# HGRN scores of the three largest levels written to place as blocks, with reordered joints between the layers

## The diff under test

- `scores` writes the products of levels 64, 32 and 16 straight into the place that they have in the triangle, one block each (1, 2 and 4 small matmuls for a tile instead of 1, 2 and 2 that yield whole columns); `pick` copies that 128x128 area at once and picks four levels instead of six. TensorE clears the area once instead of GpSimd clearing `am`. The last head's scores use banks 0 and 1 of PSUM instead of 2 and 3.
- The two `ada` halves of the HGRN output gate (`A_HOUT`) are loaded and multiplied during the HGRN input projection instead of after the head loop.
- At four joints (`normed_begin`, `normed_end`, `joint`) the residual of tile 1 is put between the halves of tile 0's work, one of its additions moves to GpSimd (`tile_added`), and weight splits move around them. The transposes of tile 1 stand three matmuls earlier among the products of tile 0. Fills (`keep`) change from 14 and 4 to 8 and 6 at the HGRN input and from 10 and 4 to 10 and 6 at the NSA input.
- In NSA, two of four saves of the transposed keys move from ScalarE to VectorE, the compression's hidden product moves from bank 4 to bank 6, and its transposes one step later; the output projection transposes the next tile 0 before its last matmuls.

```diff
+HIN_ADA = {1: {0: 0, 1: 1, 2: 2}, 2: {0: 3, 1: 4}, 3: {0: 5, 1: 6, 2: 7}, 4: {0: 8, 1: 9}}
...
-                    if t and s < 2:
-                        ada_block(A_HIN + t - 1, s)
+                    if s in HIN_ADA.get(t, ()):
+                        n = HIN_ADA[t][s]
+                        ada_block(A_HIN + n // 2, n % 2)
...
             sp.wait_ge(r_c, HH)
-            for half in range(2):
-                ada_block(A_HOUT, half)
             mlp2(0, Q_F2A, 0, (a["ada_w_2"][2], A_F2A, A_F2A - M_L2), first=True)
...
+            def tile_added(k):
+
+                pool.wait_ge(h_gate, k - 1)
+                gp.tensor_tensor(res[:, 1, 0:512], res[:, 1, 0:512], y[:, 1, 0:512], ALU.add).then_inc(p_add, 1)
...
-            gp.memset(am[0], 0.0)
-            gp.memset(am[1], 0.0).then_inc(pool_set, 1)
...
-            norms(3)
+            norm(3, 0)
+            tile_added(2)
+            norm(3, 1)
...
             norm_square(2, 0)
             post(1, 1)
-            norm_high(2, 0)
+            norm_high(2, 0, stop=2)
+            norm_square(2, 1)
+            norm_high(2, 0, start=2)
+            norm_high(2, 1)
             split(2, Q_HIN)
-            norm_square(2, 1)
-            norm_high(2, 1)
...
             norm_square(4, 0)
+            norm_square(4, 1)
             norm_high(4, 0)
-            split(2, Q_NQ)
-            norm_square(4, 1)
             act.wait_ge(nsa_in, 16)
             sc.copy(wgh[:, :, 0:48], wgs).then_inc(k_["wgh"], 1)
             norm_high(4, 1)
+            split(2, Q_NQ)
             split(3, Q_NQ)
...
+            def normed_begin(k, j):
+
+                affine_pair(k, j, 0, 0)
+                affine_pair(k, j, 0, 1)
+                low(k, 0, 0)
+
+            def normed_end(k, j, begun=1):
+
+                if begun == 1:
+                    low(k, 0, 1)
+                affine_pair(k, j, 0, 2)
+                affine_pair(k, j, 0, 3)
+                low(k, 0, 2)
+                low(k, 0, 3)
+
...
+            def gated_first(k):
+
+                gated_half(k, 1, 0, done=h_gate)
...
             residual(1, 0)
             norm_scale(2, 0)
-            normed_tile(2, 2, 0)
-            residual(1, 1)
+            gained(1, 1)
+            normed_begin(2, 2)
+            post_added(1, 1)
+            normed_end(2, 2)
             norm_scale(2, 1)
             normed_tile(2, 2, 1)
...
             def pick(h):
 
-                x, s2 = am[h % 2][:, 0:2, :], psum[:, 2:4, :]
+                x, s2 = am[h % 2][:, 0:2, :], psum[:, score_bank(h):score_bank(h) + 2, :]
                 v.wait_ge(r_s, 2 * h + 2)
                 wait(v, r_o, h - 1)
-                chain(ve.tensor_copy(x[0:64, :, 64:128], s2[0:64, :, 0:64]))
-                for l, m in enumerate(LEVELS[1:]):
-                    src = s2[:, :, 64 + 64 * l:128 + 64 * l].rearrange("p i (j r) -> p i j r", r=m)
-                    chain(ve.copy_predicated(second(x, m), MK[:, l, :].rearrange("p (j r) -> p j r", r=m).unsqueeze(1)
+                chain(ve.tensor_copy(x, s2[:, :, 0:P]))
+                for l, m in enumerate(LEVELS):
+                    if m >= 16:
+                        continue
+                    src = s2[:, :, 64 * l - 64:64 * l].rearrange("p i (j r) -> p i j r", r=m)
+                    chain(ve.copy_predicated(second(x, m), MK[:, l - 1, :].rearrange("p (j r) -> p j r", r=m).unsqueeze(1)
                                              .to_broadcast([P, 2, 64 // m, m]), src))
...
-            def up_starts(q0, k, j, m=None):
-                residual(j - 1, 0)
-                if m is not None:
-                    split_one(q0, 0)
-                    norm_scale(j, 0)
-                    gated_half(j - 1, 1, 0)
-                else:
-                    gated_half(j - 1, 1, 0)
-                    norm_scale(j, 0)
-                normed_tile(k, j, 0)
-                if m is not None:
-                    split_one(q0, 1)
-                added(1, 0, 1)
+            def joint(k, j):
+
+                normed_begin(k, j)
                 gated_half(j - 1, 1, 1)
+                low(k, 0, 1)
+                v.wait_ge(p_add, j - 2)
                 added(1, 1, 2).then_inc(p_res, 1)
+                normed_end(k, j, 2)
                 norm_scale(j, 1)
                 normed_tile(k, j, 1)
-            up_starts(Q_F2A, 3, 3, A_HOUT)
+
+            residual(2, 0)
+            split_one(Q_F2A, 0)
+            split_one(Q_F2A, 1)
+            norm_scale(3, 0)
+            gated_first(2)
+            joint(3, 3)
 
             def mlp2(t, q0, hb, gb, m=None, first=False, nxt=2048, last=False, end=False):
                 if m is not None and end:
...
             residual(3, 0)
-            for f in range(2):
-                gated_half(3, 1, f)
+            gated_first(3)
+            gated_half(3, 1, 1)
             norm_scale(4, 0)
-            normed_tile(4, 4, 0)
-            added(1).then_inc(p_res, 1)
-            split(2, Q_NQ)
+            v.wait_ge(p_add, 2)
+            added(1, 1, 2).then_inc(p_res, 1)
+            normed_begin(4, 4)
+            normed_end(4, 4)
             norm_scale(4, 1)
...
+            for b in range(2, 4):
+                v.wait_ge(k_["kT"], b + 1)
+                ve.tensor_copy(nkT.rearrange("p b h t -> p (b h) t")[:, 2 * b:2 * b + 2, :],
+                               psum[:, 4 + b, :].rearrange("p (k t) -> p k t", k=2)).then_inc(k_["kTd"], 1)
...
             mods(3, VR["ffn2"] + 8, M_END)
             split(0, Q_F2B)
+            residual(4, 0)
             split(1, Q_F2B)
-            up_starts(Q_F2B, 6, 5)
+            norm_scale(5, 0)
+            gated_first(4)
+            joint(6, 5)
...
-                    if turns is not None and k == 2:
+                    if turns is not None and k == 1:
...
-                keep(4, 6)
+                keep(6, 6)
...
+                elif second is not None:
+                    part(0, 1)
+                    second()
+                    part(0, 0)
                 else:
                     part(0, 0)
-                    if second is not None:
-                        second()
                     part(0, 1)
...
-            project_tiles(Q_HIN, 2, 2, 14)
+            project_tiles(Q_HIN, 2, 2, 8)
...
+            def clear_scores(h):
+
+                for i in range(TT):
+                    mm(psum[:, score_bank(h) + i, 0:P], zrow[0:1, 0:P], zrow[0:1, 0:P])
+
+            clear_scores(0)
+
             def scores(n):
 
                 h, i = n // 2, n % 2
                 pe.wait_ge(r_z, n + 1)
                 pe.wait_ge(r_k, n + 1)
-                wait(pe, r_am, h)
+                wait(pe, r_am, min(h, HH - 2))
                 kT = qkTh[h % 2][:, 1, i * P:(i + 1) * P]
+                dst = psum[:, score_bank(h) + i, :]
                 for l, m in enumerate(LEVELS):
-                    for z in range(2 if l else 1):
-                        ins = mm(psum[64 * z:64 * z + 64, 2 + i, 64 * l:64 * l + 64], (ke[i][:, l, :] if m > 1 else kT)[:, 64 * z:64 * z + 64],
-                                 second(qe[i][h % 2][:, l, :], m))
+                    kx, qx = (ke[i][:, l, :] if m > 1 else kT), qe[i][h % 2][:, l, :]
+                    if m >= 16:
+                        for u in range(0, P, 2 * m):
+                            mm(dst[u:u + m, u + m:u + 2 * m], kx[:, u:u + m], qx[:, u + m:u + 2 * m])
+                    else:
+                        for z in (0, 64):
+                            ins = mm(dst[z:z + 64, 64 * l - 64:64 * l], kx[:, z:z + 64], second(qx, m))
                 ins.then_inc(r_s, 1)
 
...
+                    clear_scores(h)
...
-                    pe.wait_ge(k_["kTs"], 4)
-                elif u == 2:
-                    pe.wait_ge(k_["hidst"], 1)
+                    pe.wait_ge(k_["kTs"], 2)
+                    pe.wait_ge(k_["kTd"], 2)
...
-            accumulate(Q_NOUT, 2, late=late_ob, early_high=True)
-            norm(5, 0)
+            accumulate(Q_NOUT, 2, late=late_ob, next_norm=5, early_high=True)
```

More of the change, by code:

```diff
@@ L312, in build @@
         gate_row = sem("gate_row")
+        h_gate, p_add = sem("h_gate"), sem("p_add")
         a_qk, a_qks, a_s, a_m, a_e, a_pt, a_pts, a_o, a_os = [sem("a_" + s) for s in ("qk", "qks", "s", "m", "e", "pt", "pts", "o", "os")]
@@ L324, in build @@
         k_ = {n: sem("k_" + n) for n in ("even", "evens", "wgh", "wgl", "flat", "hid", "hidst", "hidT", "hids", "kc", "kcs", "sq", "rs", "kcd", "kct", "kcts",
-                                         "vb", "vbs", "krope", "kT", "kTs", "g", "gts", "gT", "gs", "gm", "qsq", "ksq", "qT", "qTs", "qr0", "qr1", "qrT", "qrTs",
+                                         "vb", "vbs", "krope", "kT", "kTs", "g", "gts", "gT", "gs", "gm", "qsq", "ksq", "qT", "qTs", "kTd", "qr0", "qr1", "qrT", "qrTs",
                                          "cs", "cm", "ce", "cp", "cT", "cTs", "co", "cos", "tables", "clear", "free", "mask")}
@@ L338, in build, with score_bank @@
         UNITS = 2 * NH // 2
```

(71 more changed lines are left out.)

## The computation

```python
q = silu(q); log_f = log_sigmoid(f); k = -expm1(log_f)
# per chunk and head: G = cumsum(log_f)
diff = G[:, :, :, None, :] - G[:, :, None, :, :]
decay = where(causal, exp(where(causal, diff, 0.0)), 0.0)
attn = einsum('bhtk,bhsk,bhtsk->bhts', q_, k_, decay)
o = einsum('bhtk,bhkv->bhtv', q_ * exp(G), state) + einsum('bhts,bhsv->bhtv', attn, v_)
...
o = rms_norm(o, out_norm) * silu(g)
x = x + gate * (o @ w_out)
h = rms_norm(x, norm_ffn) * (1 + scale) + shift     # the next layer's input
```

## Baseline

| what | value |
|---|---|
| median of three runs | 1047.74 us |
| the profiled execution, its own time | 1047.76 us |
| its span in the trace | 1046.0 us |
| TensorE matmul busy (PE) | 996.8 us, 95% |
| VectorE busy (DVE) | 741.3 us, 71% |
| ScalarE busy (ACT) | 513.0 us, 49% |
| GpSimd busy (POOL) | 127.3 us, 12% |
| chain that ended last | PE 81%, DVE 10%, ACT 3%, DMA 2%, issue 2% |

### Its profile

The page is one execution under the profiler, slowest core; times in us unless marked ns, Lnnn a source line. Parts: engine busy times, 40 slices in busy tenths (PEclk is TensorE's granted clock), DMA queues, the critical chain, the costliest instruction groups (busy, mean ns, idle before and its releaser), DMA issues.

```text
span 1046.0 us, 15096 instructions
## 1 busy us (share of the span) xinstructions
PE 996.8 (95%) x5644; PEld 817.7 (78%) x5644; DVE 741.3 (71%) x996; ACT 513.0 (49%) x669; POOL 127.3 (12%) x147
## 2 busy tenths in 40 slices
PE   8998999999988999888999999989999989999998
PEld 6777778888866887776788888768868767888886
DVE  4777777766757779987787786888837776454454
ACT  5745374454445675652444343445367625434341
POOL 1000000000001001760510000013911210000000
PEclk9999999999999999999899999999999999999999
DMA  9993379797744976006698989556340337565541
GB/s 352 360 376 142 121 268 353 274 367 246 278 164 131 395 277 209 2 18 255 184 384 315 333 293 332 210 200 210 103 162 3 101 101 226 173 212 173 201 141 59
DMA packets 113650, 227.65 MB, mean 218 GB/s; under 512 B 5024, under 2 KB 58544, under 8 KB 113600
## 3 DMA queue, kind: packets, MB, share of 16 engines
q1 hardware_dynamic: 112048, 222.34, 59.8%
q0 software_dynamic: 1408, 4.54, 1.6%
q10 hardware_dynamic: 144, 0.10, 0.0%
HBM read 225.90 MB, written 1.06 MB: 217 GB/s over the span
## 4 chain that ended last, share of the span: by engine, by line
PE 81%; DVE 10%; ACT 3%; DMA 2%; issue 2%; SPq 1%; POOL 1%; DVEq 0%; ACTq 0%; PEldq 0%
PE psum L1757 76%; DMA raw<-in_attn_w_qkv 1%; DVE wlo L1162 1%; PE psum L2331 1%; DVE arena L1217 1%; PE psum L1775 1%; DMA adaw<-in_ada_w 1%; PE psum L2186 1%; DVE arena L1263 1%; ACT arena L753 1%; DVE res L1268 1%; PE psum L2059 1%; ACT whi L742 1%; DVE gain_b L1467 1%; DVE arena L1467 1%
## 5 line engine op out<-in xcount | busy, mean ns | idle before, releaser
L1162 DVE TENSOR_TENSOR wlo<-raw,whi 128x2048 fp32r<-128x2048 f32 (+1 forms) x160 | 316.8, 1997 | 145.7 <-ACT whi L742 145.6
L1757 PE MATMUL psum<-whi,xhi 128*128 128x512 f32 x880 | 350.6, 398 | 5.6 <-DVE xlo L1226 3.0
L1757 PE MATMUL psum<-whi,xlo 128*128 128x512 f32 x880 | 345.0, 392 | 0.0
L742 ACT CAST whi<-raw 128x2048 fp32r<-128x2048 f32 (+1 forms) x160 | 267.2, 1676 | 158.7 <-PE psum L1757 119.5
L1757 PE MATMUL psum<-wlo,xhi 128*128 128x512 f32 x880 | 343.7, 392 | 0.0
L1757 PEld LDWEIGHTS psum<-whi,xhi 128*128 128x128 f32 x880 | 166.8, 190 | 43.4 <-issue 7.1
L1757 PEld LDWEIGHTS psum<-whi,xlo 128*128 128x128 f32 x880 | 166.5, 189 | 35.6
L1757 PEld LDWEIGHTS psum<-wlo,xhi 128*128 128x128 f32 x880 | 167.0, 190 | 33.3
L1178 DVE SCALAR_TENSOR_TENSOR adaw<-adaw,crow 128x1024 f32<-128x1024 f32 x112 | 132.2, 1224 | 2.4 <-DMA adaw<-in_ada_w 2.3
L1757 PE MATMUL psum<-whi,hhi 128*128 128x512 f32 x304 | 119.4, 393 | 4.7 <-DVE wlo L1162 2.5
L1757 PE MATMUL psum<-whi,hlo 128*128 128x512 f32 x304 | 118.4, 389 | 0.0
(11 more groups left out here) (265 smaller groups left out, 953.5 us busy)
## 6 DMA issues: line engine op xcount, KB each, us to landing
adaw<-in_ada_w SPq DMA_DIRECT2D x48, 1024.0 KB, 7.4
raw<-in_ffn_w_in SPq DMA_DIRECT2D x88, 512.0 KB
raw<-in_ffn_w_out SPq DMA_DIRECT2D x44, 512.0 KB
raw<-in_w_up SPq DMA_DIRECT2D x16, 1024.0 KB
raw<-in_w_down SPq DMA_DIRECT2D x16, 1024.0 KB
raw<-in_hgrn_w_in SPq DMA_DIRECT2D x16, 1024.0 KB
raw<-in_attn_w_qkv SPq DMA_DIRECT2D x10, 1024.0 KB
adaw<-in_kv_ada_w SPq DMA_DIRECT2D x8, 1024.0 KB, 8.0
```

The source lines that it names most:

```text
L742: sc.copy(whi[:, s, 0:width], raw[:, s, 0:width]).then_inc(hi_ready[s], 1)
L1162: ve.tensor_tensor(wlo[:, s, 0:width], raw[:, s, 0:width], whi[:, s, 0:width].bitcast(F32), ALU.subtract).then_inc(lo_ready[s], 1)
L1757: return te.matmul(dst, lhsT, rhs, start=start, stop=stop, skip_group_check=open_)
```

## A guess before measuring

The prediction took VectorE to bound the HGRN head loop (45.09 of 49 us). Its terms, 3.5 + 1.5 + 8 + 1.5 - 1 = 13.5 us of gain, gave 1034 us, with 1024 to 1043 us holding it 8 times in 10.

## On the chip

Faster: a run takes 1.6% less time than it did.

The changed kernel takes 1030.25 us (median of 4 runs, 1027.09 to 1032.37) against 1047.58 us before (4 runs, 1044.75 to 1048.33): a ratio of 0.9837, 95% interval 0.9805 to 0.9869, so 1.3 to 2.0% faster. The profiled execution took 1029.76 us with a span of 1028.0 us.

The account below looks back on a forecast made before the run.

Parts of the forecast that it names:

- The joints' term: At four joints: half of TensorE's 15.7 us wait for the scaled tile goes, 8 us gained.
- The clock: Where fills are taken out: 1 us lost to new small waits and a lower granted clock together.
- The head loop's 3.5 us: HGRN head loop: two of six picks dropped per head, 5.6 us, less a larger copy and TensorE work: 3.5 us gained.
- The last head's scores: End of the HGRN head loop: these scores no longer wait for the pick before them, 1.5 us gained.
- The gate weights moved into the input projection: HGRN input projection: four passes, 4.9 us, fit VectorE's 13 us to spare; free if the weights arrive in time.
- Where these weights left: Behind the head loop: TensorE was busy with the output projection, so nothing was counted there directly.
- NSA and the transposes before the last MLP: NSA's start and the earlier transposes before the last MLP: 1.5 us gained together.
- The rival: Input projection: 2 MB more, 7 us, delays weight blocks while joints trade waits; ends near 1053 us; chance of slower 0.05.

## Afterwards

### Why the time came out below the prediction's middle

**The main cause is the order of the four joints.** TensorE's wait for the scaled tiles fell from 15.7 to 4.2 us, the time from tile 0's scaling to tile 1's from 42.0 to 28.4 us over four joints. With tile 1's residual put back behind the whole of tile 0, and everything else as changed, the kernel took 1040.55 us instead of 1030.25: this order alone is worth 10.3 of the 17.3 us (some 12 us by the ratios to the kernel before, 0.9952 and 0.9837). That includes the clock: with the order put back, the granted clock fell to 0.50 again behind three of the four joints. With the scores as before and everything else as changed it took 1032.84 us; these 2.6 us for the block scores lie within the spread of the runs, and the traces show 1.8 us for them between the ends of the first and the last pick.

**The joints' term was mis-sized.** The prediction counted half of the 15.7 us, 8 us, because tile 0's second half would come later and TensorE would stall for that instead. It doesn't: the wait for the low parts of the input rose from 3.0 to 3.3 us only. Tile 0's first half keeps TensorE busy while VectorE does the residual, so 11.5 of the 15.7 us went. As a time, the order of the joints measured 10 to 12 us, its clock included, where 8 were counted.

**The clock was counted with the wrong sign.** The prediction set 1 us for small waits and a lower granted clock, since fills are taken out. But the kernel before stood at half clock for about 17 us, all of it behind the gaps in the joints, and the changed kernel for about 4 us. With the gaps of the kernel before merely filled with unused matmuls, its joints kept their length and it still took 1043.63 us instead of 1047.93: 4.3 us of the joints' cost was the clock behind the gap. That is less than the 6 us that 12 to 13 us at half clock could cost: behind the joint into the first SwiGLU MLP the faster clock moved the next joint by 0.13 us only. The Trainium skill's page "TensorE: Matmul & The Clock Gate", Part 1, section "What's actually happening", has the clock set by how busy the array has been recently; the trace before agrees, at 0.50 behind four idle gaps of some 3 us. In the kernel with the block scores and the moved gate weights alone, only two of four gaps as long were followed by half clock.

**The head loop's 3.5 us failed.** The step was that VectorE bounds the loop, so that two of six level copies less per head, 5.6 us, would come back less a larger copy and some TensorE work. From the end of head 0's pick to that of head 6's the loop went from 35.60 to 35.26 us, 0.3 us. Two things were missed. First, VectorE saved less: the two level copies dropped were among the shorter ones (0.32 us each against the mean of 0.349, and the copies fell by 4.8 us in all instead of 5.6), and the diagonal copy at the end of each pick is held up while GpSimd runs a key product: in seven of eight heads it ends 0.30 us after the product (three of eight before), and it grew from 4.8 to 6.9 us in all. So VectorE saved 1.6 us and not 4.6. The Trainium skill's page "SBUF — State Buffer", section "SBUF: two separate sides", describes a port pair that VectorE and GpSimd share as an exclusive lock, which also takes in VectorE instructions with two inputs in SBUF against a GpSimd instruction that reads SBUF; both inputs of this copy lie there, and its length of 0.45 us alone and up to 1.40 us beside a product agrees. Second, TensorE was close behind, and it did not become "a little less loaded": its busy time for a head rose from 5.29 to 5.56 us. With the diagonal copy left out, TensorE alone made the period, some 5.53 us a head against 5.93 before, and the stretch shortened by a further 2.2 us; the share of the hold alone in that was not isolated. So there were some 2.6 us to win in this stretch and not 3.5, and why only 0.3 of VectorE's 1.6 us came back is in part open.

**The smaller terms.** The last head's scores, no longer behind the pick before them, were put at 1.5 us; between the ends of the last two picks the trace has 3.61 us instead of 5.07, so this held. The gate weights moved into the input projection were called free there. With the block scores and the moved weights alone on the kernel before, the time from tile 1's scaling to head 1's first query product on VectorE was 93.68 us against 93.64, with 3.4 us at half clock behind the joint in both: free, as predicted. The changed kernel has 93.15 us without that half clock; the kernel before with its gaps filled has 92.32, so behind its shorter joint the changed kernel is 0.8 us slower than that. Where these weights left, the prediction counted nothing. There tile 0's residual had stood behind the passes over them: with the block scores and the moved weights alone, the time from the last pick to tile 0's scaling fell from 21.12 to 20.12 us; in the changed kernel it is 20.97. NSA and the transposes before the last MLP were put at 1.5 us; from tile 1's scaling at the NSA input to tile 0's at the last joint the time fell by 2.2 us, of which about 1 us is the clock. This was read from the traces and not run by itself. The rival, that 2 MB more of weights would delay the input projection and end the kernel near 1053 us, did not come: DMA moved 308 GB/s there and TensorE was busy for 69.94 of 70 us.

That the time lies inside the range is in part luck: the head loop gave 3.2 us less than its term, and the joints with their clock gave more than theirs.

### What to carry to other kernels

Where two tiles pass one after the other through a chain of engines, put the long chain of the second tile between the halves of the first: here the matrix engine needed only the first half to stay busy. An idle gap of a few microseconds on TensorE is paid for twice, once as the gap and often again as half clock behind it, so look at the granted clock behind each gap before its worth is counted. Before an engine's saved instructions are taken as time, look at the next engine's busy time in the same loop and what the change adds to it, and at whether a neighbour holds up what remains.

### What the runs showed of the hardware

- A VectorE predicated copy of 128x256 with both inputs in SBUF takes 0.45 us alone and up to 2.14 us beside a GpSimd product, ending 0.30 us after it. The waiting shows as a longer instruction, not as idle time, and moving the copy only moved it to other products. Four level copies, whose data come from PSUM, took 1.59 us beside a product and 1.59 us without one.
- Gaps of the same length on TensorE (2.97 to 3.50 us) were followed by half clock at all four joints in one trace, and at two of them in the trace with the scores alone; a stretch at half clock behind them lasted 3.4 or 6.8 us.
